# Re-ordering the first block of a fused SSM decoder layer, and its weight casts

## The diff under test

Nothing is computed differently; what moves is order and transfers.

- The list of the opening: `ub` (the convolution's inputs) stands ahead of `ua`; the table step `k2` is cut in two and moved up among the first normalizations; the lambda column is made later; the S5 scan of both halves, its output matrices (`k6`, cut in two) and both outputs stand ahead of the last pair of RG-LRU tiles.
- The product with w_b_out (now `pb0`) comes ahead of the GLU, the one with w_a_out (now in `mg0`) behind it; block 1's x loads, norms and two of its transposes are laced into `pb0`.
- The three broadcasts of norm weights (512 KB each in SBUF) are issued behind block 1's x loads instead of in the opening.
- `w_bf` gets rows of 2112 elements instead of 2048, so that source rows and destination rows of the DRAM-to-DRAM casts are rows of their own.
- Buffers of the gates and some waits follow.

```diff
@@ -48,17 +48,17 @@
     def add(kind, b, i=0, j=0):
         out.append((kind, b, i, j))
 
-    for kind, i in (("init", 0), ("k1", 0), ("xq", 0), ("xq", 1), ("xs", 0), ("xq", 2), ("xt", 0), ("xs", 1), ("xq", 3), ("xt", 1), ("xs", 2), ("xt", 2), ("xs", 3), ("xt", 3),
-                    ("lam", 0), ("ua", 0), ("ua", 1), ("bi", 0), ("ua", 2), ("ua", 3), ("bi", 1), ("k2", 0), ("ub", 0), ("ub", 1), ("k2a", 0), ("lc", 0), ("lc", 1), ("k3", 0),
-                    ("ri", 0), ("ri", 1), ("lt", 0), ("lt", 1), ("lg", 0), ("ub", 2), ("ub", 3), ("k4", 0), ("k5", 0), ("sxm", 0), ("le", 0), ("lc", 2), ("lc", 3), ("k5", 1),
-                    ("ri", 2), ("ri", 3), ("sxa", 0), ("sxb", 0), ("lt", 2), ("lt", 3), ("lg", 1), ("ub", 4), ("ub", 5), ("g0", 0), ("g0", 1), ("sxc", 0), ("sxd", 0), ("le", 1),
-                    ("g0", 2), ("g0", 3), ("k6", 0), ("sym", 0), ("lc", 4), ("lc", 5), ("ri", 4), ("ri", 5), ("sya", 0), ("sya", 1), ("syb", 0), ("syb", 1), ("bo", 0), ("sxm", 1), ("sxa", 1),
-                    ("lt", 4), ("lt", 5), ("lg", 2), ("g0", 4), ("g0", 5), ("sxb", 1), ("ub", 6), ("ub", 7), ("sxc", 1), ("sxd", 1), ("sym", 1), ("le", 2), ("lc", 6), ("lc", 7),
-                    ("sya", 2), ("sya", 3), ("syb", 2), ("syb", 3), ("bo", 1), ("ri", 6), ("ri", 7), ("lt", 6), ("lt", 7), ("lg", 3), ("g0", 6), ("g0", 7), ("h0", 0), ("h0", 1), ("h0", 2), ("h0", 3), ("h0", 4), ("h0", 5), ("le", 3),
-                    ("glm", 0), ("gle", 0), ("gle", 1), ("glm", 1), ("gle", 2), ("gle", 3), ("h0", 6), ("h0", 7), ("pa0", 0), ("pa0", 1), ("pa0", 2), ("pa0", 3), ("pa0", 4), ("pa0", 5), ("pa0", 6), ("pa0", 7)):
+    for kind, i in (("init", 0), ("k1", 0), ("xq", 0), ("xq", 1), ("xs", 0), ("xq", 2), ("xt", 0), ("xs", 1), ("k2", 0), ("xt", 1), ("xq", 3), ("xs", 2), ("k2", 1), ("xt", 2), ("xs", 3), ("xt", 3),
+                    ("ub", 0), ("ub", 1), ("k2a", 0), ("lc", 0), ("lc", 1), ("ua", 0), ("ua", 1), ("bi", 0), ("ua", 2), ("ua", 3), ("bi", 1), ("ri", 0), ("ri", 1), ("k3", 0), ("lam", 0), ("lt", 0),
+                    ("lt", 1), ("lg", 0), ("ub", 2), ("ub", 3), ("k4", 0), ("k5", 0), ("sxm", 0), ("le", 0), ("lc", 2), ("lc", 3), ("k5", 1), ("ri", 2), ("ri", 3), ("sxa", 0), ("sxb", 0), ("ub", 4),
+                    ("ub", 5), ("lg", 1), ("sxc", 0), ("sxd", 0), ("lt", 2), ("lt", 3), ("lc", 4), ("lc", 5), ("sxm", 1), ("g0", 0), ("g0", 1), ("sxa", 1), ("sxb", 1), ("le", 1), ("g0", 2), ("g0", 3),
+                    ("ri", 4), ("ri", 5), ("sxc", 1), ("sxd", 1), ("ub", 6), ("ub", 7), ("lg", 2), ("lt", 4), ("lt", 5), ("lc", 6), ("lc", 7), ("g0", 4), ("g0", 5), ("k6", 0), ("le", 2), ("sym", 0),
+                    ("g0", 6), ("ri", 6), ("ri", 7), ("sya", 0), ("sya", 1), ("h0", 0), ("h0", 1), ("syb", 0), ("syb", 1), ("bo", 0), ("k6", 1), ("sym", 1), ("lt", 6), ("lt", 7), ("lg", 3), ("sya", 2),
+                    ("sya", 3), ("syb", 2), ("syb", 3), ("bo", 1), ("g0", 7), ("h0", 2), ("h0", 3), ("h0", 4), ("le", 3), ("h0", 5), ("h0", 6), ("h0", 7)):
         add(kind, 0, i)
-    add("xl", 1, 0)
-    add("xl", 1, 1)
+    for kind, b, i in (("xl", 1, 0), ("xl", 1, 1), ("pb0", 0, 0), ("pb0", 0, 1), ("pb0", 0, 2), ("xq", 1, 0), ("pb0", 0, 3), ("xq", 1, 1), ("xs", 1, 0), ("xl", 1, 2), ("pb0", 0, 4), ("xs", 1, 1), ("xl", 1, 3), ("pb0", 0, 5),
+                       ("xt", 1, 0), ("pb0", 0, 6), ("pb0", 0, 7), ("glm", 0, 0), ("gle", 0, 0), ("gle", 0, 1), ("xt", 1, 1), ("glm", 0, 1), ("gle", 0, 2), ("gle", 0, 3)):
+        add(kind, b, i)
     for b in range(NB):
         n = b + 1
...
@@ -67,7 +67,7 @@
         if n < NB and b == 0:
-            plan(n, (("M0", (("xq", 0), ("xs", 0), ("xl", 2))), ("M1", (("xq", 1), ("xs", 1), ("xl", 3), ("xt", 0))), ("M3", (("xt", 1),)), ("M7", (("xq", 2),)), ("W0", (("xs", 2), ("xq", 3))), ("W1", (("xt", 2), ("xs", 3))),
+            plan(n, (("M6", (("xq", 2),)), ("W0", (("xs", 2), ("xq", 3))), ("W1", (("xt", 2), ("xs", 3))),
...
@@ -363,7 +363,7 @@
-    wb_d = nc.dram_tensor("w_bf", [NENT, 128, SLOT], BF16).ap()
...
@@ -538,9 +538,9 @@
 
         def gate1(i):
 
-            if i < 4:
-                return h2_f[:, i * 512:(i + 1) * 512]
-            return hid_f[:, 4352 + (i - 4) * 512:4864 + (i - 4) * 512] if i < 6 else F(i - 6)
+            if i < 2:
+                return hid_f[:, 4352 + i * 512:4864 + i * 512]
+            return h2_f[:, (i - 2) * 512:(i - 1) * 512] if i < 6 else F(i - 6)
...
@@ -627,15 +627,15 @@
-                elif kind == "k3":
-                    for o, q, done_d in ((gB, G_FFN, dgB), (gC, G_PLE, dgC), (gD, G_FIN, dgD)):
-                        e.dma_start(out=o[:], in_=gains_d[q:q + 1, :].broadcast_to([128, D])).then_inc(done_d, 16)
                 elif kind == "xl":
                     if i < 2:
                         e.wait_ge(gout_a, 4 * b)
                     if i >= 2:
                         e.wait_ge(xs_v, 4 * b + i - 1)
                     e.dma_start(out=stmp[:, (i % 2) * 1024:(i % 2 + 1) * 1024], in_=x_d[t0 + i * 128:t0 + (i + 1) * 128, :]).then_inc(dx[i % 2], 16)
+                    if b == 1 and i == 1:
+                        for o, q, done_d in ((gB, G_FFN, dgB), (gC, G_PLE, dgC), (gD, G_FIN, dgD)):
+                            e.dma_start(out=o[:], in_=gains_d[q:q + 1, :].broadcast_to([128, D])).then_inc(done_d, 16)
...
@@ -710,9 +710,9 @@
-                elif b == 0 and (kind in ("ri", "sym") or kind == "k6"):
-                    entry = AHEAD[i if kind == "ri" else 8 + i if kind == "sym" else 10]
-                    e.dma_start(out=wb_d[entry], in_=wall_d[entry]).then_inc(dahead, 16)
+                elif b == 0 and (kind in ("ri", "k6") or kind == "sym" and i == 0):
+                    entry = AHEAD[i if kind == "ri" else 8 + i if kind == "k6" else 10]
+                    e.dma_start(out=wb_d[entry][:, 0:SLOT], in_=wall_d[entry]).then_inc(dahead, 16)
...
                 elif kind == "sya":
                     e.wait_ge(du_r[i // 2], 128 * (b + 1))
-                    e.wait_ge(s5_v, 21 * (2 * b + i // 2 + 1))
+                    e.wait_ge(s5_v, 21 * (2 * b + i // 2 + 1) if b > 0 else 42)
+                    if b == 0 and i >= 2:
+                        e.wait_ge(gout_a, i - 1)
...
@@ -828,8 +830,8 @@
                 elif kind == "sym":
-                    if b == 0 and i == 0:
-                        e.wait_ge(set_v, SET_V["out"])
+                    if b == 0:
+                        e.wait_ge(set_v, SET_V["out" if i else "half"])
                         e.wait_ge(*drain_of(("Tp", 7)))
                     e.wait_ge(s5_v, 21 * (2 * b + i + 1))
...
@@ -858,11 +860,11 @@
                     dense(("ga", b, i), slab(("ga", b, i // 2)), (i % 2) * 1024, 128, 8, lambda k: blk(hm[b % 2], k))
                 elif kind == "h0":
                     dense(("gb", b, i), slab(("gb", b, i // 2)), (i % 2) * 1024, 128, 8, lambda k: blk(hm[b % 2], k))
-                elif kind == "pa0":
+                elif kind == "mg0":
                     if i == 0:
                         e.wait_ge(glu_v, 4)
                     dense(("pa", b, i), slab(("pa", b, i // 4)), (i % 4) * 512, 128, 4, lambda k: blk(A6, k))
-                elif kind == "mg0":
+                elif kind == "pb0":
                     if i == 0:
                         e.wait_ge(a3_p, 8)
                     dense(("pb", b, i), slab(("pb", b, i // 2)), (i % 2) * 1024, 128, 8, lambda k: blk(A3, k))
...
@@ -1306,7 +1309,8 @@
                             e.wait_ge(xs_v, 4 * (b + 1))
                         if v0 > 0:
                             e.wait_ge(s5_v, v0)
-                            e.wait_ge(gout_a, 4 * b + 2 * i)
+                            if b > 0:
+                                e.wait_ge(gout_a, 4 * b + 2 * i)
                         e.wait_ge(*fill_of(("xr", b, i)))
                         e.tensor_tensor(out=v3(t0), in0=v3(xr), in1=cos3, op=ALU.mult).then_inc(s5_v, 1)
                         e.wait_ge(*fill_of(("xi", b, i)))
@@ -1360,21 +1364,21 @@
                     e.wait_ge(*drain_of(("gl", b, i)))
                     e.scalar_tensor_tensor(out=blk(A6, i).rearrange("q (c s) -> q c s", s=T8), in0=gl_tmp(i).rearrange("q (s c) -> q c s", c=NCH), scalar=1.0,
                                            in1=blk(A4, i).rearrange("q (s c) -> q c s", c=NCH), op0=ALU.add, op1=ALU.mult).then_inc(glu_v, 1)
-                elif kind == "pa0":
+                elif kind == "pb0":
+                    t = gate1(i)
+                    e.wait_ge(*drain_of(("gb", b, i)))
+                    e.wait_ge(*fill_of(("pb", b, i)))
+                    e.scalar_tensor_tensor(out=t, in0=t, scalar=1.0, in1=bank_of(("pb", b, i)), op0=ALU.add, op1=ALU.mult).then_inc(drained_by(("pb", b, i)), 1)
+                elif kind == "mg0":
                     t = gate0(i)
                     e.wait_ge(*drain_of(("ga", b, i)))
                     e.wait_ge(*fill_of(("pa", b, i)))
```

(56 more changed lines are left out.)

## The program it belongs to

```python
h = rms_norm(x, g_mix)
z = h @ w_in + b_in                    # 1024 -> u_a 512, u_b 1024, gate_a 1024, gate_b 1024
y_a = s5_mixer(u_a, ...)               # complex diagonal scan over time, gelu, GLU
y_b = rglru_mixer(u_b, ...)            # causal conv of width 4, two gates per head, real scan over time
merged = sigmoid(gate_a) * (y_a @ w_a_out) + sigmoid(gate_b) * (y_b @ w_b_out)
x = x + merged @ w_o
h2 = rms_norm(x, g_ffn)
x = x + (silu(h2 @ w_ffn_gate) * (h2 @ w_ffn_up)) @ w_ffn_down      # hidden 2816
gate_p = sigmoid(rms_norm(x, g_ple_gate) @ w_ple_gate + b_ple_gate)
x = x + gate_p * rms_norm(p @ w_ple, g_ple)
return rms_norm(x, g_final)
```

## The kernel as it stood

| | |
|---|---|
| time, median of 3 runs | 1257.19 us (1255.58 to 1314.69) |
| profiled execution | 1253.62 us, span of its slowest core 1252.1 us (cores 1219.0 to 1252.1) |
| PE busy | 1018.5 us, 81% |
| DVE / ACT / POOL busy | 650.5 / 505.7 / 191.2 us |
| chain of waits, by engine | PE 56%, DVE 12%, issue 9%, DMA 9%, ACT 7% |
| DMA | 206.14 MB, mean 165 GB/s |

### One profiled run, no edit

How to read it: one execution, slowest core, us unless ns; L and a number is a source line. 1 busy time by engine, 2 the same in 40 slices (tenths; PEclk the granted TensorE clock), 3 DMA queues, 4 the chain that set the end, 5 groups by cost and what they waited for, 6 DMA issues and landing times.

```text
span 1252.1 us, 17952 instructions; the slowest of 8 cores (1219.0 to 1252.1 us)
## 1 busy us (share of the span) xinstructions
PE 1018.5 (81%) x5632; PEld 479.2 (38%) x5632; DVE 650.5 (52%) x959; ACT 505.7 (40%) x727; POOL 191.2 (15%) x340
## 2 busy tenths in 40 slices
PE   2544556797586898999989989999989999899993
PEld 1131222363232343345434444446434444454441
DVE  5799823543464645365755454465853363422234
ACT  3643451245454235224765344136564252221132
POOL 6112210321122211001001111000101110000011
PEclk9866677898798899899999999999999999999997
DMA  8998996899885672664541653945434458354321
GB/s 175 195 175 144 161 193 134 218 186 238 175 186 125 209 237 87 200 238 153 166 152 59 194 176 98 322 136 186 135 118 116 146 151 285 134 170 151 102 93 67
DMA packets 93915, 206.14 MB, mean 165 GB/s; under 512 B 41936, under 2 KB 46096, under 8 KB 93648
## 3 DMA queue, kind: packets, MB, share of 16 engines
q1 hardware_dynamic: 76752, 141.91, 35.7%
q0 software_dynamic: 16640, 62.50, 25.4%
q10 hardware_dynamic: 432, 0.59, 0.2%
HBM read 199.82 MB, written 45.88 MB: 196 GB/s over the span
## 4 chain that ended last, share of the span: by engine, by line
PE 56%; DVE 12%; issue 9%; DMA 9%; ACT 7%; SPq 2%; POOL 2%; DVEq 0%; ACTq 0%; POOLq 0%
PE ps L769 30%; PE ps L912 5%; PE ps L942 5%; PE ps L885 4%; DMA slot<-w_bf 3%; PE ps L897 3%; PE ps L922 3%; DVE lcx L1276 2%; DMA z_rows<-w 2%; PE ps L776 2%; DMA x_res<-x 1%; DVE h L1114 1%; DMA u_rows<-w 1%; PE ps L932 1%; SPq L648 1%
## 5 line engine op out<-in xcount | busy, mean ns | idle before, releaser
L769 PE MATMUL ps<-h,slot 128*128 128x512 bf16 x1216 | 287.2, 397 | 21.4 <-ACT ftmp L953 17.9
L769 PE MATMUL ps<-hm,slot 128*128 128x512 bf16 x896 | 219.5, 396 | 22.2 <-DMA slot<-w_bf 11.3
L769 PEld LDWEIGHTS ps<-h,slot 128*128 128x128 bf16 x1216 | 122.0, 101 | 179.0 <-issue 49.9
L1406 DVE TENSOR_TENSOR hid<-ftmp,ps 128x512 bf16<-128x512 f32 x88 | 59.3, 684 | 186.1 <-ACT ftmp L953 116.3
L769 PEld LDWEIGHTS ps<-hm,slot 128*128 128x128 bf16 x896 | 88.5, 101 | 138.2 <-issue 46.2
L953 ACT ACTIVATE ftmp<-ps 128x512 f32<-128x512 f32 x88 | 51.3, 597 | 99.1 <-PE ps L769 60.8
L912 PE MATMUL ps<-slot,hid 128*128 128x512 bf16 x384 | 85.7, 379 | 1.3 <-DVE hid L1406 1.3
L693 POOL TENSOR_SCALAR rcol<-stat 128x1 f32<-128x1 f32 x80 | 21.3, 266 | 416.7 <-ACT hid L1068 145.2
L1276 DVE SCALAR_TENSOR_TENSOR lcx<-a2r,colp_sb,lcx 128x512 f32<-128x512 bf16 (+1 forms) x96 | 75.2, 783 | 11.0 <-DVE lcx L1276 0.9
L953 ACT ACTIVATE hid<-ps,hcol 128x512 f32<-128x512 f32 x58 | 39.2, 685 | 100.1 <-PE ps L769 100.0
L922 PE MATMUL ps<-slot,hid 128*128 128x512 bf16 x320 | 72.3, 379 | 0.0
(11 more groups left out here) (179 smaller groups left out, 1386.0 us busy)
## 6 DMA issues: line engine op xcount, KB each, us to landing
slot<-w_bf SPq DMA_DIRECT2D x196, 512.0 KB, 4.6
slot<-wall POOLq DMA_DIRECT2D x52, 512.0 KB, 11.3
w_bf<-slot POOLq DMA_DIRECT2D x52, 512.0 KB, 10.8
x_res<-x SPq DMA_DIRECT2D x16, 512.0 KB, 8.4
out<-x_res SPq DMA_DIRECT2D x16, 512.0 KB, 3.4
stmp<-x SPq DMA_DIRECT2D x12, 512.0 KB, 6.3
w_bf<-wall POOLq DMA_DIRECT2D x11, 512.0 KB, 16.3
gB<-gains SPq DMA_DIRECT2D x8, 512.0 KB, 6.5
```

What stands on the lines that cost most here:

```text
L769: mm = e.matmul(bank, lhsT=w[:, c0 + k * step:c0 + k * step + 128], rhs=rhs(k), start=(k == 0), stop=(k == kt - 1))
L1406: e.tensor_tensor(out=blk(hid, i), in0=F(i % 2), in1=bank_of(("fu", b, i)), op=ALU.mult).then_inc(drained_by(("fu", b, i)), 1)
```

## Measured

Change in run time: +0.63%.

The changed kernel takes 1262.76 us (median of 20 runs) against 1256.30 us for the kernel before (20 runs): a ratio of 1.0063, interval 1.0037 to 1.0090. It is slower by 0.6%, where 2.2% less was forecast.

A forecast was written before the change was run, and what follows sets the result against it. Opening bound by VectorE chains and waits, the FFN behind by weights: 25 us from waits plus 10 us VectorE idle gives 35 us, of which 28 remain: 1257 - 28 = 1229 us, range 1209 to 1250 us.

The forecast's parts named there:

- 35 us would come off the opening: Opening up to block 0's product with w_o: the merge should end some 35 us earlier, near 204 us instead of 239 us.
- 25 us from the two waits between the last scan and w_o: About 14 us of w_b_out product moved into the wait for the S5 trip, plus the 11.3 us stall for x.
- 10 us from VectorE's idle time: In the 42 us up to 172 us VectorE works 28.9; about 10 of 13 idle us won by earlier S5 output.
- the w_b_out product would fill the wait for z: Eight groups of 1.7 us, about 14 us, move from behind the GLU into its 14.5 us wait for the trip.
- a trip through DRAM costs what it did: S5 output's trip ahead of the GLU: the 14.5 us wait of before was used, with no term for a longer trip.
- the 11.3 us stall before block 1's transposes would go: Transposes queued in TensorE among the w_b_out products wait 11.3 us for x; counted as saved within the 25 us.
- the S5 output would be made earlier and 10 us of VectorE's idle time be won: Up to 172 us: S5 output made beside scans instead of after them, winning about 10 of 13 idle us.
- 28 of the 35 us would reach the end: Behind the opening, weights bound block 0's FFN; 28 us of the 35 us remain, later blocks unchanged.
- the transfers' idle time of before, some 22 us: About 16 us in the 58 us stretch, about 3 us in each neighbouring stretch; an earlier start can use it.
- row-by-row casts might add a few microseconds: Start of the kernel: row-by-row casts, with broadcasts moved away from there, may add a few microseconds of gain.
- The way in which the time was said to end slower, at 1267 us: Queued w_b_out holds up the GLU; x loads and three broadcasts precede late weight fetches: another 10 us or so, 1267 us.

## Afterwards

### Why the prediction was wrong

**The main cause.** The DRAM-to-DRAM weight casts are steps of the list that was reordered, and the new order issues four of them at 148 to 152 us (slowest core), behind a GpSimd copy that waits for a scan and just ahead of the S5 output's trip through DRAM. Two things follow. The transfers are idle while the casts are held: over 90 to 130 us their share fell from 0.99 to 0.59 (mean of the cores). Then the trip runs into the casts: its first half took 43 to 48 us instead of 6 to 14 us, the read of its second half was issued 28 us later (209.1 against 180.9 us, mean of the cores), and what hangs on it, block 1's transposes and the GLU, came late. So w_o started 9.7 us later than before (244.2 against 234.5 us, mean of the cores), TensorE waited 3.2 us more for weights behind it, block 0's down-projection started 14.4 us later, and the kernel ended at 1262.76 instead of 1256.30 us, a ratio of 1.0063. Two runs show that the place of the casts is the cause. With four of them issued at 99 to 109 us in the changed kernel and nothing else changed, the trip's halves took 6 to 10 and 22 to 25 us, the down-projection started at 403.3 us and the ratio was 1.0000. With four casts of the kernel before moved from about 107 us to about 152 us and nothing else changed, w_o started 21.8 us later and that kernel had a ratio of 1.0148.

**That 35 us would come off the opening**: this step failed first, and it is the largest. The sum took 25 us from the two waits between the last scan and w_o and 10 us from VectorE's idle time; on the slowest core w_o started 4.1 us later instead of 35 us earlier, and from the end of the last scan to w_o it took 69.6 us instead of 67.2 us. The product did fill the wait, but the sum left the wait as long as it was: it put the cost of the moved casts at nothing, because it never asked where the reordered list would put them. The parts of the sum follow.

**That the w_b_out product would fill the wait for z** (the S5 output, 14 us): right in the main. Six of its eight groups ran at 184.5 to 195 us while z was on its way; the last two stood behind block 1's transpose.

**That a trip through DRAM costs what it did**: wrong, and this took the gain away. The trip of one half took 5 to 14 us where it left ahead of the casts' backlog and 39 to 50 us where it left into it; others took 13 to 33 us. The Trainium skill, DMA: Bandwidth & Descriptors, section "Issuing engines are not separate DMA queues", says that transfers begun by Scalar, Sync or GpSimd run on the same 16 DMA engines and interleave. This case's traces agree: Sync's writes of z slow down with what GpSimd has issued (6.1 us and 46.6 us on core 1, with and without the earlier casts).

**That the 11.3 us stall before block 1's transposes would go**: wrong, it became 24.5 us (17 to 25 us by core). The loads of x wait for buffers that the S5 output frees and stand in Sync's queue behind both trips. Putting the transposes back changed nothing (ratio 1.0083), since the GLU then waited 28.9 us for z in the same place.

**That the S5 output would be made earlier and 10 us of VectorE's idle time be won**: wrong. The last scan ended at 175.5 us against 173.8 us, and the output of the first half, made only when both halves are scanned, went out at 158.9 instead of 132.6 us, on the slowest core. VectorE waited 4.6 and 7.9 us for GpSimd's products, which in the new list gate the S5 output. This late start alone was not what cost the time: with the first half's output moved ahead again and the casts left in place, its trip was over by 121 us on core 1, the second half's took 42 us, and the ratio was 1.0092.

**That 28 of the 35 us would reach the end**: the changed kernel had no gain to pass on, and where another run did make the opening shorter, little or nothing got through. With five casts moved behind the trips w_o started 9.5 us sooner than in the kernel before, but TensorE then waited 25.3 us for weights ahead of the down-projection (5.4 us in the kernel before), which started 14.7 us later (ratio 1.0117). With the four casts early w_o started 6.4 us and the down-projection 3.3 us sooner than before, and the ratio was 1.0000 (0.9965 to 1.0036), so a gain of that size cannot be told from none. The prediction did see that weights bound the FFN behind the opening, and counted the transfers' idle time of before, some 22 us, as room; the new order added idle time of its own, 16 us over 90 to 130 us.

**That row-by-row casts might add a few microseconds**: no; alone they gave 0.9984 (0.9950 to 1.0017).

The way in which the time was said to end slower, at 1267 us, named a w_b_out product held up by the last scan, and x loads and broadcasts ahead of late fetches. The slower end came, by another way: casts issued late.

What stays open: no run separates the two effects of the late casts. Moving five casts behind the trip took the backlog away and left the idle time, and the loss came back as waits for weights; no run fills the idle time and keeps the trip long. Nor does any run show what the opening's new order would bring with the transfers as full at 90 to 130 us as before (the best had 0.79).

### What to carry to other kernels

Where a stage behind the one that is reordered is bound by transfers, ask first when each transfer is issued in the new order: an issue that stands in an in-order queue behind a compute wait moves with that wait. Taking away the stall that is seen (24.5 us here) can bring out the next one: find a landmark further on (here the first product of the down-projection) and see whether it moves with the stall. If it doesn't, look for where the wait has gone, as in the run with the casts moved behind the trips, where w_o came 19 us sooner than in the changed kernel and TensorE waited 16.7 us longer for weights. A landmark that itself waits for the engine in question, as a cast that needs an emptied slot does, cannot tell which of the two was late.

### What the runs showed of the hardware that was not expected

- Eight writes of 32 KB each, in short runs, up to the issue of the read that waits for them, took 5 to 14 us at best and 39 to 50 us behind several casts of 512 KB slabs from GpSimd; other cases lay at 13 to 33 us. Issuing them also slows down: on core 1 eight of them took Sync 4.5 us with four casts issued earlier and 22.2 us in the changed kernel.
- Full transfers are not equally fast. From 130 to 172 us the changed kernel had a share of 1.02 at 149 GB/s; with four casts issued earlier it was 0.99 at 186 GB/s (core 1 of each).
- The padded rows turned the eleven DRAM-to-DRAM casts from 16 packets each into 128 (93915 packets in all before, 95147 after, 112 x 11 more), at no measurable cost or gain.
